# Keeping the turned rows of a mixture-of-experts block in DRAM as high and low parts

**Trace summary.** One profiled execution on the slowest core, in us unless ns is written; L12 is line 12 of the kernel. 1 busy time (PEld: TensorE's weight loads), 2 busy tenths in 40 slices (PEclk: granted clock), 3 DMA queues, 4 the chain that ended last, 5 costly groups with the idle time before them and its releaser, 6 DMA issues.

```text
span 2644.3 us, 50979 instructions
## 1 busy us (share of the span) xinstructions
PE 2598.9 (98%) x11816; PEld 2141.1 (81%) x11817; DVE 1771.2 (67%) x2561; ACT 1234.8 (47%) x1753; POOL 1321.0 (50%) x1090
## 2 busy tenths in 40 slices
PE   7999999999999999998999999999999999999998
PEld 6888888888888888876888888888888888888886
DVE  5544565556555555678777877777777767767758
ACT  3233332232333233326665665666666655656633
POOL 3000002220122002368887887778878777777753
PEclk9999999999999999998999999999999999999999
DMA  7223423442344334538988988889898878888888
GB/s 294 96 95 103 149 98 112 152 151 99 115 134 144 122 102 127 191 122 267 284 257 243 295 275 242 261 220 279 253 278 249 276 211 243 254 231 235 240 246 295
DMA packets 183231, 531.32 MB, mean 201 GB/s; under 512 B 37498, under 2 KB 55724, under 8 KB 183184
## 3 DMA queue, kind: packets, MB, share of 16 engines
q1 hardware_dynamic: 97664, 350.71, 36.7%
q0 software_dynamic: 65008, 162.14, 26.1%
q10 hardware_dynamic: 20512, 17.89, 2.2%
HBM read 435.34 MB, written 125.53 MB: 212 GB/s over the span
## 4 chain that ended last, share of the span: by engine, by line
PE 50%; DMA 2%; DVE 1%; issue 1%; DVEq 0%; POOL 0%; ACT 0%; ACTq 0%; POOLq 0%; SPq 0%; PEldq 0%
PE ps_gu L1896 11%; PE ps_gu L1894 11%; PE ps_gu L1895 11%; PE ps_y L1896 5%; PE ps_y L1895 5%; PE ps_y L1894 5%; PE ps_h L1950 1%; DMA expert_raw<-acc_odd 0%; DMA acc_odd<-outs_home,sidx 0%; DVE expert_lo L2118 0%; DMA out<-acc_tile 0%; DMA rows_home<-h_dram,gidx 0%; POOL rows_home L1819 0%; DVE expert_raw L2223 0%; DMA first_pad<-h_dram 0%
## 5 line engine op out<-in xcount | busy, mean ns | idle before, releaser
L1819 POOL DMA_INDIRECT rows_home<-h_dram,gidx x648 | 819.2, 1264 | 197.5 <-issue 196.6
L2118 DVE TENSOR_TENSOR expert_lo<-expert_raw,expert_hi 128x1024 f32 (+1 forms) x390 | 459.9, 1220 | 131.6 <-ACT expert_hi L1982 128.4
L1894 PE MATMUL ps_gu<-expert_hi,xl 128*128 (+1 forms) x1352 | 528.3, 391 | 11.7 <-DVE xl L2134 7.3
L1896 PE MATMUL ps_gu<-expert_hi,xh 128*128 (+1 forms) x1352 | 528.1, 391 | 0.0
L1895 PE MATMUL ps_gu<-expert_lo,xh 128*128 (+1 forms) x1352 | 527.6, 390 | 0.0
L1213 DVE TENSOR_TENSOR ul<-rows_home,uh 128x1024 fp32r<-128x1024 f32 x185 | 226.7, 1225 | 409.8 <-ACT uh L959 405.8
L131 POOL TENSOR_SCALAR rstd<-mean 128x1 f32<-128x1 f32 x29 | 7.4, 254 | 848.0 <-ACT junk L978 847.7
L1982 ACT ACTIVATE expert_hi<-expert_raw 128x1024 f32 (+1 forms) x390 | 391.5, 1053 | 36.5 <-issue 36.0
L662 PE MATMUL ps_t<-hh,ul 128*128 128x512 f32 x1024 | 401.9, 392 | 3.8 <-DVE hl L1451 3.8
L663 PE MATMUL ps_t<-hl,uh 128*128 128x512 f32 x1024 | 399.3, 390 | 0.0
L664 PE MATMUL ps_t<-hh,uh 128*128 128x512 f32 x1024 | 399.2, 390 | 0.0
(11 more groups left out here) (414 smaller groups left out, 3983.7 us busy)
## 6 DMA issues: line engine op xcount, KB each, us to landing
expert_raw<-experts SPq DMA_DIRECT2D x396, 512.0 KB, 5.8
rows_home<-units SPq DMA_DIRECT2D x190, 512.0 KB, 3.2
rows_home<-h_dram,gidx POOLq DMA_INDIRECT x656
h_dram<-outs_home ACTq DMA_DIRECT2D x17, 512.0 KB
acc<-x SPq DMA_DIRECT2D x4, 2048.0 KB, 8.6
expert_raw<-acc_odd SPq DMA_DIRECT2D x16, 512.0 KB, 8.0
expert_raw<-x POOLq DMA_DIRECT2D x14, 512.0 KB, 4.1
acc_odd<-outs_home POOLq DMA_DIRECT2D x13, 512.0 KB, 13.0
```

What stands on the lines that cost most here:

```text
L1819: nc.gpsimd.indirect_dma_start(xs[s][:, g * DQ:(g + 1) * DQ], None, h2_quarters, bass.IndirectOffsetOnAxis(ap=gidx[s][:, g:g + 1], axis=0) ...
L1894: nc.tensor.matmul(out_, sl, vh, start=first, stop=False)
L1896: return nc.tensor.matmul(out_, sh, vh, start=False, stop=last)
L2118: V.tensor_tensor(l_, raw[:, p, :], h_, ALU.subtract).then_inc(piece_ready, 1)
```

**Starting point.**

| | us |
|---|---|
| time, median of three runs | 2649.48 |
| the profiled execution's own time | 2646.03 |
| its span in the trace | 2644.3 |
| TensorE matmul busy | 2598.9 (98%) |
| VectorE busy | 1771.2 (67%) |
| ScalarE busy | 1234.8 (47%) |
| GpSimd busy | 1321.0 (50%) |

**Reference program.**

```python
def swiglu(h, w_gate, w_up, w_down):
    return (jax.nn.silu(h @ w_gate) * (h @ w_up)) @ w_down

h2 = rmsnorm(x, g_ffn).reshape(b * s, d)
shared = swiglu(h2, s_gate, s_up, s_down)
routed = routed_experts(h2, w_router, router_bias, e_gate, e_up, e_down)
x = x + (shared + routed).reshape(b, s, d)
return rmsnorm(x, g_final)
```

**Change tried.** The first program makes the two parts of each turned tile itself (`y_hi` by a ScalarE copy, `y_lo` by a VectorE subtraction in place, in the space of `h2t` and of the pool mixer's parts) and stores them in two DRAM tensors, each with one contiguous row per partition, by four DMA transfers for each part. The last stage fetches both parts straight into `xh` and `xl`, of which there are three now, for blocks 4 to 10; the copy, the subtraction and, for blocks 4 and 5, the transpose are left out there. The gathers for blocks 4 and 5 stay. The even and odd tiles of the accumulators share a semaphore.

```diff
+DIRECT = 4
-    turned = nc.dram_tensor("turned", [FIRST_FILL + 1, D, P], F32, kind="Internal").ap()
+    turned = [nc.dram_tensor(f"turned_{part}", [FIRST_FILL + 1, P, D], F32, kind="Internal").ap()
+              for part in ("hi", "lo")]
-        ph = sb("ph", [P, T], F32R)
-        pl = sb("pl", [P, T], F32R)
+        pool_parts = sb("pool_parts", [P, 2, T], F32R)
+        ph, pl = pool_parts[:, 0, :], pool_parts[:, 1, :]
+        y_hi = pool_parts[:, :, :].rearrange("p a (k t) -> p (a k) t", t=P)
+        y_lo = h2t[:, :, :].bitcast(F32R)
...
-            def store_turned(n):
+            def high_turned(n):
 
                 act.wait_ge(y_copied, n + 2)
+                copy(y_hi, h2t[:, :, :]).then_inc(turned_hi, 1)
+
+            def store_turned(n, part, made, rows):
+
+                act.wait_ge(made, n + 1)
                 carry(act, marks)
-                act.dma_start(turned[ds1(n)].rearrange("o (k p) t -> p (o k) t", p=P), h2t[:, :, :]
-                              ).then_inc(turned_out, 16)
+                for g in range(Q):
+                    act.dma_start(turned[part][ds1(n)].rearrange(
+                        "o (q r) (g f) -> r (o q) g f", q=Q, g=Q)[:, :, g, :],
+                        rows[g * (P // Q):(g + 1) * (P // Q), :, :].rearrange("r (q b) t -> r q (b t)", q=Q).bitcast(F32)).then_inc(turned_out, 16)
...
                         if before is not None and d == 0:
                             y_copy(i + before * TT)
+                        if before is not None and d == 1:
+                            store_turned(i + before * TT, 0, turned_hi, y_hi)
                         act.wait_ge(raw_in[k % 2], 8 * ub + 16 * ((k + 2) // 2 + 2))
                         split_hi(ub + (k + 4), k + 2)
                         if before is not None and d == 0:
-                            store_turned(i + before * TT)
+                            high_turned(i + before * TT)
                             score(i + before * TT)
+                        if before is not None and d == 1:
+                            store_turned(i + before * TT, 1, turned_lo, y_lo)
...
+            def low_turned(n):
+
+                dve.wait_ge(turned_hi, n + 1)
+                dve.wait_ge(logits_done, n + 2)
+                V.tensor_tensor(y_lo, h2t[:, :, :], y_hi, ALU.subtract).then_inc(turned_lo, 1)
...
                         if before is not None and d == 1:
+                            low_turned(i + before * TT)
                             choose(i + before * TT)
...
-        xh = [sb(f"xh{s}", [P, KD, P], F32R) for s in range(2)]
-        xl = [sb(f"xl{s}", [P, KD, P], F32R) for s in range(2)]
+        xh = [sb(f"xh{s}", [P, KD, P], F32R) for s in range(3)]
+        xl = [sb(f"xl{s}", [P, KD, P], F32R) for s in range(3)]
...
+        def direct_home(t):
+
+            return (2, 0, 1)[(t - DIRECT) % 3]
...
-            def gate_up(j, s, e):
-                pe.wait_ge(xs_split, j + 1)
+            def gate_up(j, s, e, direct=None):
+                if direct is None:
+                    home = s
+                    pe.wait_ge(xs_split, j + 1)
+                else:
+                    home = direct_home(direct)
+                    pe.wait_ge(rows_in[home], (direct - DIRECT) // 3 * 32 + 32)
...
             def load_rows(t):
-                s = t % 2
-                act.wait_ge(xs_split, n * 2 + (t - 1))
+
+                home = direct_home(t)
+                if t > DIRECT:
+                    act.wait_ge(gu_done, n * 2 + (t - 2))
                 carry(act, marks)
-                for q in range(Q):
-                    act.dma_start(xt[s][q * PQ:(q + 1) * PQ, :].rearrange("r (k t) -> r k t", k=KD),
-                                  turned[SHARED_TILES[t], q * DQ:(q + 1) * DQ, :].rearrange(
-                                      "(k r) t -> r k t", r=PQ)).then_inc(rows_in[s], 16)
-
+                for part, rows in ((0, xh[home]), (1, xl[home])):
+                    act.dma_start(rows[:, :, :].rearrange("p k t -> p (k t)").bitcast(F32), turned[part][SHARED_TILES[t]]
+                                  ).then_inc(rows_in[home], 16)
+
+            load_rows(DIRECT)
             for t in range(2, NSH):
                 gate_sigmoid(n * 2 + t, t % 2)
-                if t + 2 < NSH:
-                    x_high(n * 2 + (t + 2), t % 2, (t + 2 - AHEAD) // 2 * 64 + 64 if t + 2 >= AHEAD else None)
+                if t + 3 < NSH:
+                    load_rows(t + 3)
...
-                if t + 4 < NSH:
-                    load_rows(t + 4)
...
-                if t + 2 < NSH:
+                if t + 2 < DIRECT:
                     x_low(n * 2 + (t + 2), t % 2)
...
-                if t + 3 < AHEAD:
-                    x_turn(n * 2 + (t + 3), (t + 3) % 2, n * 64 + ((t + 3) // 2 + 1) * 64)
```

More of the change, by code:

```diff
@@ L340, in route @@
         turned_out = sem("turned_out")
+        turned_hi = sem("turned_hi")
+        turned_lo = sem("turned_lo")
         x_mean = sem("x_mean")
@@ L997, in y_copy @@
                 if rows is h2t:
-                    act.wait_ge(turned_out, min(n, FIRST_FILL) * 16 + 16 if isinstance(n, int) else n * 16 + 16)
+                    act.wait_ge(turned_out, min(n, FIRST_FILL) * (16 * 2 * Q) + 16 if isinstance(n, int)
+                                else n * (16 * 2 * Q) + 16)
                 for b in range(2):
@@ L1101, in _ @@
             act.dma_start(h2_dram[S:S + P, :], h2[:, :]).then_inc(h2_out, 16)
-            act.dma_start(turned[FIRST_FILL, 0:P, :], tri[:, :]).then_inc(turned_out, 16)
+            act.dma_start(turned[0][FIRST_FILL], h2[:, :]).then_inc(turned_out, 16)
             act.wait_ge(x_in[0], 16)
@@ L1236, in y_scale, with pool_group @@
                                        ).then_inc(y_normed, 1)
-            def pool_group(c, g):
+            def low_turned(n):
+                dve.wait_ge(turned_hi, n + 1)
+                dve.wait_ge(logits_done, n + 2)
+                V.tensor_tensor(y_lo, h2t[:, :, :], y_hi, ALU.subtract).then_inc(turned_lo, 1)
+            def pool_group(c, g, before=None):
                 w = WINDOWS[g]
@@ L1259, in pool_group @@
                 wait(dve, mixed_done, c * G + g)
+                if before is not None and g == 0:
+                    dve.wait_ge(turned_out, before * (TT * 16 * 2 * Q) + 16)
                 V.tensor_copy(ph[:, :], pooled[:, :])
@@ L1366, in front @@
                     split_lo(base + k + 2, k)
-                    pool_group(c, q)
+                    pool_group(c, q, before)
                     split_lo(base + k + 3, k + 1)
@@ L1661, in mixture @@
     KP = KD // 2
-    PQ = P // Q
     with ExitStack() as ctx:
@@ L1712, in mixture @@
         y_out = hand.y_out
-        rows_in = [sem(f"rows_in{s}") for s in range(2)]
+        rows_in = [sem(f"rows_in{s}") for s in range(3)]
         tile_in = [sem(f"tile_in{k}") for k in range(TILES)]
-        odd_in = [sem(f"odd_in{k}") for k in range(ODDS)]
         z_summed = sem("z_summed")
@@ L1790, in load_odd @@
                     sp.wait_ge(z_summed, t - ODDS + 1)
-                sp.dma_start(tile_odd[k][:, :], acc_tiles[1][FINAL[t][0]]).then_inc(odd_in[k], 16)
+                sp.dma_start(tile_odd[k][:, :], acc_tiles[1][FINAL[t][0]]).then_inc(tile_in[t % TILES], 16)
             for t in range(3):
@@ L1915, in gate_up @@
                         kd = 2 * p + b
-                        last = three(ps_gu[s][:, :], xh[s][:, kd, :], xl[s][:, kd, :],
+                        at = kd if direct is None else kd % Q * 2 + kd // Q
+                        last = three(ps_gu[s][:, :], xh[home][:, at, :], xl[home][:, at, :],
                                      ph_[:, b * 512:(b + 1) * 512], pl_[:, b * 512:(b + 1) * 512],
@@ L1970, in _ @@
                 if t + 2 < NSH:
-                    gate_up(n * 2 + (t + 2), t % 2, NE)
+                    gate_up(n * 2 + (t + 2), t % 2, NE, t + 2 if t + 2 >= DIRECT else None)
                 if t + 1 < NSH:
@@ L1996, in pieces_hi, with x_high @@
                     copy(dst, raw[:, p, :]).then_inc(piece_hi, 1)
[L1998 to L2002, removed]
+            def x_high(j, s):
+                act.wait_ge(xs_turned, j + 1)
                 wait(act, gu_done, j - 1)
@@ L2193, in sum_tile @@
                 k = t % TILES
-                dve.wait_ge(tile_in[k], (t // TILES + 1) * 16)
-                dve.wait_ge(odd_in[t % ODDS], (t // ODDS + 1) * 16)
+                dve.wait_ge(tile_in[k], (t // TILES + 1) * 32)
                 return V.tensor_tensor(tile_acc[k][:, :], tile_acc[k][:, :], tile_odd[t % ODDS], ALU.add
```

**Forecast.** The prediction took TensorE and the DMA engines, both nearly full in the last stage, as the bound. It summed 2649.5 us, minus 0.5 coming back, plus 3 for added DMA work, to 2652 us, range 2645 to 2659.

**Outcome.** The kernel needs nearly the same time, 0.22% more.

| | before | after |
|---|---|---|
| median, us | 2649.01 (9 runs) | 2654.32 (9 runs) |
| ratio, 95% interval | | 1.0022 (1.0013 to 1.0030) |
| profiled execution's own time, us | 2646.03 | 2646.83 |
| its span, us | 2644.3 | 2645.1 |

The kernel became slower by about 5.7 us (the difference of the means; the medians differ by 5.3 us), 0.22% with an interval of 0.13% to 0.30%. The profiled execution after is the shortest of its nine, so its trace shows where work moved, but not the whole loss; a second trace, of 2651.32 us, stands with the experiments.

What follows compares the result with a forecast made beforehand.

Steps and rivals of the forecast that it cites:

- VectorE already waits for a tile of the odd accumulator: Last stage: VectorE was already waiting for an odd accumulator tile, 8.18 us on its way, while DMA work was added.
- 6.8 us more of the DMA engines, half of it absorbed: Last stage: fetching both parts for seven blocks takes 20.3 us against 13.5 us; some 3 us reach TensorE.
- the first fetch was to fall before the DMA engines are full: Last stage: a reason why about half of the 6.8 us of added DMA work would be absorbed.
- a less loaded VectorE absorbs some: Last stage: VectorE, relieved of subtractions (1.13 us each) and two transposes, helps absorb about half of the 6.8 us.
- 0.5 us comes back: Last stage, 2550 to 2600 us: lighter VectorE and ScalarE return 0.5 us of the 0.65 us that TensorE idles.
- nothing for the first program: First program: twelve tiles' copies, subtractions and seven more DMA issues each cost nothing, as TensorE is busy 199.94 of 200 us.

**Why the prediction was right in direction and too small.**

The prediction was slower by about 2.5 us (2652 us, range 2645 to 2659; the largest chance, 0.63, on a change within 0.2%); measured were 2654.32 us and a loss of 5.7 us (ratio 1.0022, 1.0013 to 1.0030). Direction and range held. The loss forecast was less than half of the measured one, which lies just above 0.2%, with the interval on both sides of that edge.

**The main cause: the extra bytes of the last stage, above all the 2 MB for blocks 4 and 5.** The kernel fetches both parts for seven blocks there, 7.34 MB for 2.62 MB, among the accumulator loads, result stores and the last scatter. With both parts for five blocks only (2 MB fewer) it took 2649.80 us, ratio 1.0009 (1.0000 to 1.0018). With all of the bytes behind the new first program the ratio was 1.0022 in two measurements of the change itself, 1.0026 with the parts made but not stored, and 1.0021 (1.0012 to 1.0030) with five blocks and the 2 MB fetched after all, some 25 us later and into memory that nobody reads. The clearest pair ran on one chip in the same rounds: 2649.80 us with five blocks, 2654.38 us with seven and no stores. By the times, some 3 of the 5.7 us are these 2 MB. The evidence is not beyond doubt: the kernel with five blocks was measured once, and its interval touches those of the others. The new last stage behind the old first program measured 0.9998 and 1.0018, on average about 2 us.

**How bytes become TensorE's time.** The step was named in the prediction: VectorE already waits for a tile of the odd accumulator. In the trace after it stood 9.54, 3.26 and 2.68 us at such sums where the kernel before has 4.77 and 1.73 us. VectorE works in order, so the hidden rows of the next block are late, and TensorE waited 1.74 us at that place in one trace and 2.63 us in another, for 0.65 us before. All traces bear this out: ahead of the last block TensorE's waits for hidden rows sum to 1.4 to 3.9 us in the seven with the added 1.5 to 2 MB (the change, its last stage alone, the parts not stored, the fetches made later or added to the kernel before) and to 0.5 to 1.1 us in the four without them (the kernel before, the new first program alone twice, five blocks). The difference is some 2 us, so the waits show a part of the loss and not all of it. The Trainium skill, "DMA: Bandwidth & Descriptors", section "Queues, rings and completion order", says that each DMA engine takes turns between the queues that have work, a packet at a time. The traces fit this: the last scatter, on GpSimd's queue, took 10.07 to 10.65 us in six traces with 1 MB of fetches issued on ScalarE's queue in the microsecond ahead of it and more 3 to 4 us later, and 6.25 to 8.31 us in four without them.

**The place of the fetches is not what counts.** My first theory afterwards was that fetches beside the last scatter delay it and that this is the loss. With no fetch near it TensorE's wait after the scatter was gone, but the kernel still measured 1.0021; in its trace later odd tiles came late instead (one sum waited 6.46 us).

**The term "6.8 us more of the DMA engines, half of it absorbed".** The fetches took 19.25 us of all sixteen engines and not 13.5 us: 5.8 us more, so this size was nearly right. The price of it, about 3 us, was a guess and too small. One of its reasons failed: the first fetch was to fall before the DMA engines are full, but it was issued at 2549.7 us, with the engines at nine tenths already and beside the last scatter. Another, that a less loaded VectorE absorbs some, failed with the next term. The last stage alone does not settle the price: its two ratios are a gain of 0.5 us and a loss of 4.8 us.

**The term "0.5 us comes back" was wrong.** VectorE did get lighter by 8.83 us of work from 2550 to 2600 us, and ScalarE by 6.28 us, and none of it came back: TensorE was busy 48.26 us of the 50, and 47.37 us in the second trace, against 49.35 us. The 0.65 us that TensorE waited there before came behind VectorE's 4.77 us at the sum of an odd tile, so it was the odd tile that set it and not the copies and subtractions that were taken away.

**The term "nothing for the first program" is not refuted and not proved.** It was argued from a stretch, 800 to 1000 us, in which TensorE is full, and it is as full after (199.94 of 200 us). But the first program goes on to about 1196 us, and from 1100 to 1200 us TensorE was busy 89.87 us of 100 before and 88.02 us after; that end should have been looked at. The last tile's parts are stored from 1084 us on, shortly ahead of that stretch, beside loads for which TensorE already waits 1.1 us. In four of the six traces with these stores that wait is as before (1.15 us), in two it is 1.95 and 2.55 us. In all six the second program's first gate/up matmul starts 1198.8 to 1204.3 us after the beginning, in the four with the old first program 1196.4 to 1197.7 us. The times do not bear the loss out: the new first program alone measured 1.0001 and 1.0005, with intervals that hold no change, and leaving out the stores did not help (1.0026, 1.0016 to 1.0035), although in its trace that matmul starts at 1196.6 us.

**What stays open.** Each half alone adds up to some 3 us (means of two measurements each: 1.0003 and 1.0008), the whole is 5.7 us. With intervals of about 0.1% on each, and a last stage whose own two measurements lie 0.2% apart, the runs do not tell whether the missing 2 to 3 us are in that spread or need both halves. The single traces can't tell either: each shows one execution out of a spread of 10 us, and several, the one of the kernel before and that without the stores among them, show one of the shorter executions of their kernel. By the traces the order would be the other way round: the start of the second program is some 4 us later with the stores, on average, while the stretch from the last scatter to the end grows by only about 1 us with the new last stage (94.5 to 96.4 us in five traces for 93.7 to 94.8 us in three with the old one), and five blocks took 95.2 us there too. The main cause rests on the times and on TensorE's waits, not on these stretches.

**What to carry to other kernels.**

Where TensorE is full and an engine that works in order sums tiles that come by DMA, taking work off that engine can gain nothing, as here, while extra bytes cost: look at which wait ends last there, and price a change by the DMA that it adds ahead of that wait. Splitting once and storing the parts doubles the bytes of every later fetch, but bytes and time differ: the parts of five blocks took the DMA engines no longer than their rows had (13.7 us for 13.5 us), and what cost was to fetch two blocks more, whose gathers stayed. A change that moves a store should be priced at the store's new place, here the end of a program, and not in the middle of the loop.

**What the runs showed of the hardware.**

A DMA share near 1 (it can pass 1 in this view) did not mean that no more bytes could move. From 2580 to 2600 us the engines were at a share of 1.08 with 326 GB/s before and 1.02 with 413 GB/s after:

```profile
2580.00:2600.00 20.00, 20.00 (x91) 16.45 (x91) 19.14 (x26) 10.85 (x20) 8.05 (x8) 1.00 1.08 326
```

```profile
2580.00:2600.00 20.00, 20.00 (x92) 16.47 (x91) 15.35 (x22) 7.18 (x15) 4.60 (x7) 1.00 1.02 413
```

The fetches in runs of 512 bytes moved 2.62 MB in 13.5 us of all engines (194 GB/s), those of whole 4 KB rows 7.34 MB in 19.25 us (381 GB/s). The Trainium skill, "DMA: Bandwidth & Descriptors", section "Specifications", puts the smallest transfer for line rate at 512 bytes. The runs do not show that the length of the runs alone halves the rate: a slow fetch also was 128 KB to 32 partitions, a fast one 512 KB to 128, and the store of the last tile before, in runs of 512 bytes from 128 partitions, moved 0.26 MB in 0.9 us of all engines between 1068 and 1080 us (some 290 GB/s).

With a wait of 3.92 us on TensorE the granted clock fell to 0.50, the lower of its two levels (1.2 and not 2.4 GHz), and stayed there from 2575.6 to 2580 us (mean 0.84 over 20 us); with waits of 0.65 to 2.63 us at the same place it did not fall (1.00). At the end of the first program it did after a wait of 2.55 us (0.50 from 1098 to 1100 us, mean 0.83 over 10 us).
